# A decoder block on eight cores: more staging for the input, a convolution tap on ScalarE, other share bounds

## What was changed

Five parts. The choice of the share becomes a chain of branches on equality to one of four bodies, each of which jumps to one end. The bounds move: the shares go from 1238, 1066, 942 and 850 tokens to 1220, 1070, 952 and 854. The lead-in takes the number of staging buffers (`NST`, at most 6) and of buffers for cast pairs (`NXB`, 3 or 4) from the space left, where both were 3, and share 0 makes one early pair of own blocks without a cast instead of two. In `up`, the last tap with the bias goes from VectorE to ScalarE, and the other two taps, SiLU and the product follow one unit later (`settle`). The last products take `8 // len(sh.O)` output blocks ahead in place of two, with the weights in that order, and the last four stores have semaphores of their own.

```diff
     def body(e, eng):
         v = eng.value_load(which[0:1, 0:1])
+        last = len(progs) - 1
+        for j in range(last):
+            if j:
+                nc.switch_bb("%s_else%d" % (e, j))
+            eng.br_eq(v, j, "%s_go%d" % (e, j), "%s_else%d" % (e, j + 1) if j + 1 < last else "%s_share%d" % (e, last))
+            nc.switch_bb("%s_go%d" % (e, j))
+            eng.br("%s_share%d" % (e, j))
         for j, (S, final_waits) in enumerate(progs):
-            with eng.If(v == j):
-                S.replay(e, eng, eng_sem, chan_sem, final_waits)
+            nc.switch_bb("%s_share%d" % (e, j))
+            S.replay(e, eng, eng_sem, chan_sem, final_waits)
+            eng.br("%s_fin" % e)
...
-BOUNDS = (0, 1238, 2304, 3246, 4096)
+BOUNDS = (0, 1220, 2290, 3242, 4096)
...
-        for _ in range(2):
+        for i in range(2):
             if len(keys) >= 2:
                 pairs.append((keys.pop(0), keys.pop(0)))
-            else:
+            elif i == 0:
                 pairs.append((own.pop(0), own.pop(0)))
                 self.late += pairs[-1]
...
+def weight_order(sh):
+
+    keys = [p[0] for p in weight_plan() if p[0][0] not in ("hq", "hkv")]
+    tail = [k for k in keys if k[0] == "fd" and k[1] > 2]
+    n = 8 // len(sh.O)
+    first = [("fd", g, c) for g in (3, 4) for c in range(n)]
+    rest = [("fd", g, c) for c in range(n, 16) for g in (3, 4)]
...
+    spare = (kro - A2) // 8192 + (ARENA - A3 - 20480 - 4 * NK - 5 * 1024 - 2048 - 4096 - 1024 - 4096 - 1024 - 5120) // 8192
+    NXB = 4 if spare > 7 else 3
+    NST = min(spare - NXB, 6)
...
-    for i in range(3):
+    for i in range(NST):
         v, t = P1.tile([16, 128], F32, "xw%d" % i)
...
             f_d.units.append(Unit(lambda i=i: oload(i), 0.0, pos=-9.0,
-                                  ok=lambda i=i, g=g, c=c: (not c or at("ld%d" % (g - 1)) > 0) and at("own") >= i - 3
-                                  and at("cast") >= min(i - 3, nc_)))
+                                  ok=lambda i=i, g=g, c=c: (not c or at("ld%d" % (g - 1)) > 0) and at("old") >= i - 1 and at("own") >= i - NST
+                                  and at("cast") >= sh.ncast[max(i - NST + 1, 0)] - 1))
...
-                ts(y, A__[:, lo + 2:lo + 2 + m], C("fcw", 3 * jc + 2), C("fcb", jc), ALU.mult, ALU.add, rd, [Ty_[x]])
-                stt(y, A__[:, lo + 1:lo + 1 + m], C("fcw", 3 * jc + 1), y, ALU.mult, ALU.add, rd + [Ty_[x]], [Ty_[x]])
-                stt(y, A__[:, lo:lo + m], C("fcw", 3 * jc + 0), y, ALU.mult, ALU.add, rd + [Ty_[x]], [Ty_[x]])
-                if gi == 0:
-                    act(y, y, AF.Silu, [Ty_[x]], [Ty_[x]])
-            tt(fT[:, j % NFT, lo:lo + m], yg[:, x, 0:m], yu[:, x, 0:m], ALU.mult, [Tyg[x], Tyu[x]], [TfT[j % NFT]])
+                act(y, A__[:, lo + 2:lo + 2 + m], AF.Identity, rd, [Ty_[x]], scale=C("fcw", 3 * jc + 2), bias=C("fcb", jc))
+                settle()
+                late.append((gi, y, A__, lo, m, jc, rd, Ty_[x], x, j))
+
+    def settle():
+
+        if not late:
+            return
+        gi, y, A__, lo, m, jc, rd, Ty, x, j = late.pop(0)
+        stt(y, A__[:, lo + 1:lo + 1 + m], C("fcw", 3 * jc + 1), y, ALU.mult, ALU.add, rd + [Ty], [Ty])
+        stt(y, A__[:, lo:lo + m], C("fcw", 3 * jc + 0), y, ALU.mult, ALU.add, rd + [Ty], [Ty])
+        if gi == 0:
+            act(y, y, AF.Silu, [Ty], [Ty])
+        else:
+            tt(fT[:, j % NFT, lo:lo + m], yg[:, x, 0:m], y, ALU.mult, [Tyg[x], Ty], [TfT[j % NFT]])
...
-    ps = [[bank(8) for _ in sh.O] for _ in range(2)]
+    npre = 8 // len(sh.O)
+    ps = [[bank(8) for _ in sh.O] for _ in range(npre)]
     for g in (3, 4):
-        for c in range(2):
+        for c in range(npre):
...
```

More of the change, by code:

```diff
@@ L205, in body @@
         v = eng.value_load(which[0:1, 0:1])
-        for j, (S, final_waits) in enumerate(progs):
-            with eng.If(v == j):
-                S.replay(e, eng, eng_sem, chan_sem, final_waits)
+        last = len(progs) - 1
[5 more added lines that the diff above has]
+            eng.br("%s_share%d" % (e, j))
+        for j, (S, final_waits) in enumerate(progs):
+            nc.switch_bb("%s_share%d" % (e, j))
+            S.replay(e, eng, eng_sem, chan_sem, final_waits)
+            eng.br("%s_fin" % e)
+        nc.switch_bb("%s_fin" % e)
+        if e == SP:
+            for x in range(4):
+                eng.wait_ge(chan_sem["last%d" % x], 16)
     with nc.Block() as block:
@@ L392, in __init__ @@
             for h, b in enumerate(pr):
-                if g >= 2 and 128 * b + 128 > max(self.s - 4, 0) and 128 * b < self.e:
+                if b not in self.late and 128 * b + 128 > max(self.s - 4, 0) and 128 * b < self.e:
                     self.own.append((b, g, h, True))
-        self.ncast = len(self.own)
         for b in self.late:
             g = [i for i, pr in enumerate(pairs) if b in pr][0]
-            self.own.append((b, g, pairs[g].index(b), False))
+            self.own.insert(4 + self.late.index(b), (b, g, pairs[g].index(b), False))
+        k, self.ncast = 0, []
+        for o in self.own:
+            self.ncast.append(k)
+            k += o[3]
+        self.order = weight_order(self)
 def split(n, most):
@@ L467, in weight_plan @@
     return plan
+def weight_order(sh):
[4 more added lines that the diff above has]
+    rest = [("fd", g, c) for c in range(n, 16) for g in (3, 4)]
+    assert sorted(first + rest) == sorted(tail)
+    return keys[:-len(tail)] + first + rest
 def plan_offsets(plan):
@@ L694, in share_program @@
     ring("A", [ringo + i * 4096 for i in range(NSLOT)], [4096] * NSLOT,
-         [b for b, pl in enumerate(plan) if pl[0][0] not in ("hq", "hkv")])
+         [windex[k] for k in sh.order])
     kro = A0 + 16 * NU * 2 + 4 * NK * 2 + NA * 4 + 6 * NA * 2
@@ L709, in xplace @@
         xt[b] = v, [[S.region(o + h * 4096 + i * 1024, 1024, "x") for i in range(4)] for h in range(2)]
-    xplace(6, xfo)
+    xplace(-1, xfo)
     P1 = Pool_(A0, ARENA)
@@ L734, in share_program @@
     xbo = []
-    for i in range(3):
+    for i in range(NXB):
         xbo.append(P1.tile([16 * GW], BF16, "xb")[1].lo)
     xoo = []
-    for i in range(3):
+    for i in range(NST):
         v, t = P1.tile([16, 128], F32, "xw%d" % i)
@@ L742, in share_program @@
         xoo.append(t.lo)
-    slot = {0: 6}
-    use = {b: -3 + b for b in range(3)}
-    lastown = max(g for _, g, _, c in sh.own if c)
+    slot = {0: -1}
+    use = {b: b - NXB for b in range(NXB)}
+    lastown = max(g for _, g, _, c in sh.own)
     slotneed = {}
@@ L748, in share_program @@
         pick = dict(use)
-        if g > lastown and not sh.late:
-            for r in range(3):
-                pick[3 + r] = use.get(3 + r, max(sh.own[i][1] for i in range(len(sh.own)) if i % 3 == r))
+        if g > lastown:
+            for r in range(NST):
+                pick[NXB + r] = use.get(NXB + r, max(sh.own[i][1] for i in range(len(sh.own)) if i % NST == r))
         b = min(pick, key=lambda b: (pick[b], b))
         slot[g] = b
-        if b >= 3 and b not in use:
-            slotneed[g] = max(i for i in range(len(sh.own)) if i % 3 == b - 3)
+        if b >= NXB and b not in use:
+            slotneed[g] = max(i for i in range(len(sh.own)) if i % NST == b - NXB)
         use[b] = g
-    rslab = {g: 3 + g if sh.late and g < 2 else g % 3 for g in range(NG)}
-    rstdx, Trstdx = P1.slabs(5, [GW], F32, "rstdx")
+    rslab = {g: 3 if sh.late and g < 1 else g % 3 for g in range(NG)}
+    rstdx, Trstdx = P1.slabs(4, [GW], F32, "rstdx")
     epsx, Tepsx = P1.slabs(2, [GW], F32, "epsx")
@@ L777, in share_program @@
     TcT = latent_regions()
-    for b in range(3):
+    for b in range(NXB):
         xplace(b, xbo[b])
@@ L785, in xtile @@
         if b not in xt:
-            xplace(b, xoo[b - 3])
+            xplace(b, xoo[b - NXB])
         return xt[b]
@@ L806, in oload @@
         b = sh.own[i][0]
-        dma(SP, xo_[i % 3].rearrange("p k n -> p (k n)"), xg[b * 128:b * 128 + 128, :], "xw%d" % (i % 3), reads=behind,
-            writes=[Txo[i % 3]])
+        y = i % NST
+        dma(SP, xo_[y].rearrange("p k n -> p (k n)"), xg[b * 128:b * 128 + 128, :], "xw%d" % y, reads=behind,
+            writes=[Txo[y]])
         F1.mark("old", i)
@@ L814, in cast @@
         for q in range(2):
-            act(v[:, h, 8 * q:8 * q + 8, :], xo_[i % 3][:, 8 * q:8 * q + 8, :], AF.Copy, [Txo[i % 3]],
+            act(v[:, h, 8 * q:8 * q + 8, :], xo_[i % NST][:, 8 * q:8 * q + 8, :], AF.Copy, [Txo[i % NST]],
                 Tx[h][2 * q:2 * q + 2])
-        F1.mark("cast", i)
+        F1.mark("cast", sh.ncast[i])
     def wload(k):
@@ L951, in own @@
         for k in range(16):
-            stt(u_own[:, k, o:o + n], xo_[i % 3][:, k, x0:x0 + n], C("g1", k), rstdx[:, y, 128 * h + x0:128 * h + x0 + n],
-                ALU.mult, ALU.mult, [Txo[i % 3], Tcst, Trstdx[y]], [Tu[k]])
+            stt(u_own[:, k, o:o + n], xo_[i % NST][:, k, x0:x0 + n], C("g1", k),
```

(15 more changed lines are left out.)

## The program it belongs to

```python
def causal_dwconv3(u, w):            # y[t] = sum_k w[k] * u[t - 2 + k]
    ...
u = rmsnorm(h, ln1_g[l])
z = u @ w_in[l]                      # 2048 -> 3*1024 | 768 | 512 | 64 | 2*2048
zb, zc, zv, q_lat, kv_lat, k_rope, gates = jnp.split(z, IN_SPLIT_IDX, axis=-1)
gate_a, gate_b = jnp.split(jax.nn.sigmoid(gates + b_gate[l]), 2, axis=-1)
y_conv = (zb * causal_dwconv3(zc * zv, conv_w[l])) @ w_conv_out[l]
q = (rmsnorm(q_lat, q_a_g[l]) @ w_q_b[l])...      # 16 heads x 192
kv = (rmsnorm(kv_lat, kv_a_g[l]) @ w_kv_b[l])...  # 16 heads x (128 + 128)
...                                               # QK norm, rotary tail
y_mla = causal_block_attention(q, k, v) @ w_mla_out[l]
h = h + (gate_a * y_conv + gate_b * y_mla) @ w_o[l]
u = rmsnorm(h, ln2_g[l])
a = causal_dwconv3(u @ w_ffn_up[l], ffn_conv_w[l]) + ffn_conv_b[l]   # 2048 -> 2*5632
a_gate, a_up = jnp.split(a, 2, axis=-1)
h = h + (jax.nn.silu(a_gate) * a_up) @ w_ffn_down[l]                 # 5632 -> 2048
```

## Where the time went without the edit

| | value |
|---|---|
| median of the runs | 2489.04 us |
| profiled execution, its time | 2486.7 us |
| profiled execution, span of core 5 | 2485.2 us |
| spans of cores 0, 4 (share 0) | 2480.0, 2472.0 us |
| spans of cores 1, 5 (share 1) | 2483.3, 2485.2 us |
| spans of cores 2, 6 (share 2) | 2399.3, 2399.9 us |
| spans of cores 3, 7 (share 3) | 2417.2, 2417.0 us |
| core 5, busy: TensorE | 2360.3 us (95%) |
| core 5, busy: VectorE | 1479.8 us (60%) |
| core 5, busy: ScalarE | 867.9 us (35%) |

### One profiled run, no edit

How to read it: one execution, slowest core, us unless ns; L and a number is a source line. 1 busy time by engine, 2 the same in 40 slices (tenths; PEclk the granted TensorE clock), 3 DMA queues, 4 the chain that set the end, 5 groups by cost and what they waited for, 6 DMA issues and landing times.

```text
span 2485.2 us, 48816 instructions; the slowest of 8 cores (2399.3 to 2485.2 us)
## 1 busy us (share of the span) xinstructions
PE 2360.3 (95%) x16666; PEld 1539.7 (62%) x16666; DVE 1479.8 (60%) x3315; ACT 867.9 (35%) x1832; POOL 168.2 (7%) x322
## 2 busy tenths in 40 slices
PE   3779999999999999999999999989999998999988
PEld 2656666666666666666666666656656665666555
DVE  2663777877877871111212248865884788488842
ACT  4644888888888861111112330000000000000000
POOL 1000000000000000000000000001001000100011
PEclk9889999999999999999999999999999999999989
DMA  8352212121122145444448434434434433544266
GB/s 194 101 123 48 50 24 44 24 54 37 32 50 41 28 110 117 77 72 71 72 76 218 70 62 73 75 54 80 79 56 70 80 69 58 79 73 81 46 120 133
DMA packets 67247, 187.67 MB, mean 76 GB/s; under 512 B 7648, under 2 KB 19168, under 8 KB 65824
## 3 DMA queue, kind: packets, MB, share of 16 engines
q0 software_dynamic: 45792, 136.37, 33.2%
q1 hardware_dynamic: 21184, 47.89, 5.6%
HBM read 304.40 MB, written 15.88 MB: 129 GB/s over the span
## 4 chain that ended last, share of the span: by engine, by line
PE 64%; DVE 22%; issue 8%; DMA 2%; ACT 2%; DVEq 1%; SPq 0%; ACTq 0%; POOL 0%; POOLq 0%
PE ps L585 64%; DVE arena L599 11%; DVE arena L603 7%; DVE arena L612 5%; ACT arena L592 2%; DMA arena<-wkvin 1%; DVEq L183 1%; DMA arena<-xg 1%; DMA arena<-wall 0%; SPq L619 0%; SPq L205 0%; ACT L592 0%; ACTq L183 0%; POOL arena L619 0%; DVE arena L616 0%
## 5 line engine op out<-in xcount | busy, mean ns | idle before, releaser
L585 PE MATMUL ps<-arena 128*128 128x356 bf16 (+6 forms) x16666 | 2360.3, 303 | 114.9 <-DVE arena L603 43.7
L585 PEld LDWEIGHTS ps<-arena 128*128 128x128 bf16 x16666 | 1539.7, 98 | 935.3 <-issue 146.2
L603 DVE TENSOR_TENSOR arena<-ps,arena 128x356 f32<-128x356 f32 (+4 forms) x778 | 388.8, 501 | 649.8 <-PE ps L585 627.9
L603 DVE TENSOR_TENSOR arena<-arena 128x356 f32<-128x356 f32 (+13 forms) x1332 | 543.3, 448 | 206.5 <-ACT arena L592 176.2
L592 ACT ACTIVATE arena<-arena 128x356 f32<-128x356 f32 (+8 forms) x453 | 252.4, 576 | 963.5 <-DVE arena L599 841.4
L592 ACT ACTIVATE arena<-ps,arena 128x356 bf16<-128x356 f32 (+9 forms) x848 | 420.4, 539 | 410.0 <-PE ps L585 384.9
L599 DVE SCALAR_TENSOR_TENSOR arena<-arena 128x356 f32<-128x356 f32 (+6 forms) x809 | 426.9, 541 | 85.8 <-ACT arena L592 25.8
L619 POOL DMA_DIRECT2D arena<-wall x302 | 159.5, 528 | 2180.0 <-PE ps L585 2143.3
L592 ACT ACTIVATE arena<-ps 128x356 f32<-128x356 f32 (+5 forms) x526 | 245.2, 500 | 111.5 <-PE ps L585 108.4
L612 DVE TENSOR_SCALAR arena<-arena 128x356 f32<-128x356 f32 (+2 forms) x266 | 123.9, 466 | 29.9 <-DVE arena L603 1.5
L599 DVE SCALAR_TENSOR_TENSOR arena<-ps,arena 128x256 bf16<-128x256 f32 (+1 forms) x45 | 18.6, 463 | 1.2 <-ACT arena L592 0.8
(11 more groups left out here) (3 smaller groups left out, 0.3 us busy)
## 6 DMA issues: line engine op xcount, KB each, us to landing
arena<-wall POOLq DMA_DIRECT2D x182, 512.0 KB, 5.2
arena<-wall POOLq DMA_DIRECT2D x48, 320.0 KB, 4.4
arena<-xg SPq DMA_DIRECT2D x9, 1024.0 KB, 10.4
arena<-xo SPq DMA_DIRECT2D x16, 534.0 KB, 13.2
arena<-wall POOLq DMA_DIRECT2D x32, 256.0 KB, 3.7
arena<-wall POOLq DMA_DIRECT2D x32, 224.0 KB, 5.0
outT<-arena SPq DMA_DIRECT2D x32, 178.0 KB, 3.2
arena<-wkvin SPq DMA_DIRECT2D x16, 320.0 KB, 11.8
```

Of the source, the lines that this page charges most:

```text
L585: S.add(PE, lambda e: e.matmul(out, lhsT=lhsT, rhs=rhs, start=start, stop=stop), reads, writes, cost=max(width(rhs) / 2400.0, 0.055) + 0.003)
L603: S.add(DVE, lambda e: e.tensor_tensor(out=out, in0=in0, in1=in1, op=op), reads, writes, cost=dcost(out, in0, in1) + held)
```

## Measured

Faster: a run takes 2.7% less time than it did.

The changed kernel takes 2421.9 us (median of 4 runs, the fastest 2420.54), against 2489.14 us before: a ratio of 0.9728, 95% interval 0.9709 to 0.9747. The profiled execution took 2420.54 us.

The account below looks back on a forecast made before the run. Cores 1 and 5 (share 1) set the time, with TensorE busy 2360 of 2485 us on core 5. Sum: 2489 - 36 - 20 - 2 + 5 = 2436, a little less for the clock: 2428 us, range 2412 to 2445.

Parts of the forecast that it names:

- the FFN loses nearly all of its 37 us: FFN of share 1: TensorE's 37.3 us of waits for VectorE, in 36 pieces, nearly all go; counted as 36 us.
- some 8 us for the clock in the whole kernel: Whole kernel: a TensorE that idles less also keeps its clock, taking the forecast from 2436 to 2428 us.
- ScalarE takes 2 x 0.57 us and so VectorE stops pacing: FFN convolution: first tap on ScalarE cuts VectorE's time per gate and up pair from 5.42 to 4.28 us, below TensorE's 4.85.
- the lead-in gives share 1 15 to 25 us: Lead-in: five staging buffers in place of three on share 1 bring back 15 to 25 us; counted as 20.
- the choice of the share gives 1 or 2 us: Branching to a share's program body: the new choice gives 1 or 2 us; counted as 2.
- the bounds cost share 1 about 5 us, free 34 us on share 0 and make shares 2 and 3 a floor: Token split: share 1 gains four tokens, share 0 loses 18; cores 2, 6, 3, 7 at 2415 to 2425 us less lead-in gains.
- The rival, ScalarE loading tables at each change of function: FFN: table loads between first tap and SiLU make ScalarE pace, lead-in gives nothing; about 2495 us, chance of slower 0.02.

## Looking back

### Why the prediction was right, and where its sum was lucky

**The main cause.** In the FFN of share 1, VectorE was the slower engine: 5.42 us of convolution per pair of products against 4.83 us of matmuls. TensorE had to stop for it, 37.3 us in all on core 5, and lost another 18 us to a lower clock and slower starts behind the stops. The changed convolution needs no stop. In the kernel before, the new convolution alone took the FFN of core 5 from 1010.7 to 955.6 us; with the old convolution put back into the changed kernel the time rose from 2421 to 2469 and 2472 us. The rest of the change turned this gain of one share into one of the kernel: the new convolution alone made the kernel 0.7% faster (2470 us), because share 0 (cores 0 and 4) then ended last, at 2468 us.

**The step "the FFN loses nearly all of its 37 us": right in place, too small.** It gave 50.7 us on core 5, with four more tokens in the share, and 55.1 us on equal tokens. The prediction priced this at the 37 us of waits and allowed some 8 us for the clock in the whole kernel. The stops cost more than that: the clock was granted at 0.77 on average in the 12 us behind the last one and 0.89 around an earlier one, and the 32 matmuls of a pair between two stops took 4.99 us, where a pair took 4.84 us after the change. The 55.1 us close as a sum: 37.3 us of waits, and 17.7 us by which the same 6351 matmuls were busy for less, 955.6 in place of 973.3 us. Five stretches of the old FFN, 185 us together, had a mean granted clock below 1.00; weighted by their lengths they lack 13 us of full clock, an estimate from rounded means, and the slower starts behind 36 stops account for the rest.

**The step "ScalarE takes 2 x 0.57 us and so VectorE stops pacing": only a small part of the gain.** With the tap left on VectorE and only the rest put off by a unit, the kernel took 2427.9 us, 7 us over the whole change and some 42 us under the old convolution. The order alone cut the pair from 5.42 to 5.05 us, since no operation then reads what the first tap has just written (0.38 us from its start to the next in place of 0.57), and an excess of 0.22 us a pair fits into the debt that eight PSUM banks can carry. ScalarE's help brought the last 7 us, 8.2 us in the FFN of core 5 (968.2 to 960.0). Without the delay it did harm: 2530 us, because VectorE waited 0.9 us in every unit for ScalarE's answer. The prediction's sum has no term for the delay, yet the delay is what makes the change work.

**The step "the lead-in gives share 1 15 to 25 us": a little too large, and read from the wrong wait.** The FFN of core 5 began 13.6 us earlier, that of core 1 12.9 us. The prediction took 21.6 us of the waits for a load of x that had to wait for a staging buffer. It was the wait from the start of the program to the first matmul, which began at 21.58 us before, at 21.32 us after, and at 21.24 us with three staging buffers in the changed kernel: the buffers have no hold on it. What fell is the rest: of 45.9 us of waits behind the first matmul 35.8 were left, those for ScalarE down from 33.0 to 22.6 us. That the term came out near its range is in part luck. With three staging buffers and three pair buffers in the changed kernel, cores 1 and 5 were 6 and 9 us slower, so the buffers account for that much. The remaining 5 to 7 us were not taken apart, and kernels that are alike up to the FFN began it on core 5 as far as 5 us apart (1448.4 to 1453.7 us). On share 0 the five buffers are worth more, 28 to 36 us on its two cores, but its new pairing needs them: against the kernel before, the stage behind its lead-in began only 20 us earlier on core 0 (142.2 to 121.8 us).

**The step "the choice of the share gives 1 or 2 us": right at the start, too small at the end.** Each engine of a core passes over the program bodies of other shares ahead of its own and behind it. GpSimd's first load on core 5 came 1.4 us earlier after the change. From the last VectorE operation to the end of the span core 5 needed 9.4 us before and 3.9 after, core 0 14.3 and 4.0, core 3 2.5 and 2.4. Before the change it grew with the number of bodies that the core still had to pass over: three for share 0, none for share 3. The last stores changed on all shares alike and did nothing for share 3, which speaks for the choice and not for their semaphores; neither was run by itself, so this is argued and not shown. On core 3, which had three bodies to pass over at the start, GpSimd's first load came 13 us earlier, and the first matmul 13.5 us earlier (33.10 to 19.55 us). In the waits of GpSimd on that core before the change, and then in those after it, this is the row:

```profile
POOL arena L619 <- issue: 22.0, 1, 22.0
```

```profile
POOL arena L646 <- issue: 8.9, 1, 8.9
```

**The step "the bounds cost share 1 about 5 us, free 34 us on share 0 and make shares 2 and 3 a floor": right.** With the old bounds in the changed kernel, cores 0 and 4 took 2433 and 2435 us, 32 and 31 us more, and the kernel 2435.7 us; cores 1 and 5 were 5.6 us faster on average, which is the price of the four tokens. The bounds are worth 14 to 15 us to the kernel. The floor came out close to where it was put: cores 2 and 6 ended at 2416 and 2419 us and now set the time, so that the last microseconds won on share 1 don't count.

**The rival, ScalarE loading tables at each change of function, did not occur.** The page after the change, of core 6, has five table loads, as the page before has, of core 5; core 5 has five after the change too:

```profile
L619 ACT ACT_TABLE_LOAD x5 | 6.4, 1283 | 20.6 <-DMA arena<-wkvin 16.1
```

This agrees with the Trainium skill ("ScalarE: Activation LUTs", section "Table sets: the hidden batching unit"), by which cheap functions such as identity are in every set.

**Why the total came out.** The forecast for share 1 was a gain of 61 us (36 in the FFN, 20 in the lead-in, 2 by the choice, 8 by the clock, less 5 for the tokens), and core 5 gained 69.8 us: 50.7 in the FFN, 13.6 ahead of it and 5.5 behind it, the tokens included. The FFN and the end were set too low and the lead-in too high, so the errors partly met; and share 2, whose core 6 ends 3.5 us later than core 5, kept the kernel at 2421 us.

### What to carry to other kernels

When VectorE paces TensorE, count its time from start to start and not by durations, and look whether each operation reads what the one before it wrote: putting the dependent operations off by one unit can give more than moving one of them to another engine, and an operation moved to another engine needs that delay first, or the round trip costs more than the work. A small excess per unit is nearly free as long as the buffers between the engines carry the debt to the next stretch that pays it back. In a kernel split in unequal shares, read the spans of all cores ahead of each change: a gain on the slowest share ends where the next one stands, and the bounds have to move with it.

### What the runs showed of the hardware

- A VectorE tensor-scalar operation of 356 f32 columns (0.47 us) was followed 0.57 us after its start by an operation that reads its result, and 0.38 us after its start by one that does not. Behind an eviction (0.52 us) the two distances were 0.63 and 0.45 us, there with a different operation following. The Trainium skill ("VectorE: DVE Perf Modes", section "The DRAIN you can't avoid") says of eight tensor copies in a row that a semaphore behind each one costs nothing extra, though an operation that isn't held back starts earlier. Where the next operation reads the result, these traces differ: it starts 0.18 to 0.19 us later.
- ScalarE's Identity with a scale and a bias taken from the constants took 0.69 us for 356 columns, SiLU without them 0.50 us on the same tile shape. The Trainium skill ("ScalarE: Activation LUTs", section "What ACT_TABLE_LOAD costs") adds some 93 ns for each pointer operand; the 0.19 us for two agree.
- VectorE could fall some 18 to 19 us behind TensorE before TensorE stopped for it: 30 pairs at 0.6 us a pair, 18 pairs at 1.08 us. Eight PSUM banks hold four pairs, 19 us of matmuls.
- With three bodies of other shares ahead of its own, core 3 issued its first load 13 us later under the chain of conditions than under the compact branches; with three behind it, core 0 ended 10 us later after its last VectorE operation. The branches were not changed by themselves, so at the end the new semaphores of the last stores are not ruled out.
